# Even mixer's loop: another order of the mLSTM and LRU operations on VectorE and ScalarE

## What was changed

The operations stay the same ones; their order on two engines and the place of some waits change.

- DVE: before, a turn ran scaled input (t-1), LRU taps (t), scans and LRU output (t-1), mLSTM taps (t). After, it runs LRU taps (t), scaled input and scans (t-1), mLSTM taps (t), and then the LRU output (t-1): add, times gelu, high part, low part.
- ACT: before, a turn ran tanh, silu, exp and tanh of the decay, a split, q, k, v copies, sqrt, gelu. After, it runs silu, tanh, q, k, v copies, the split, exp and tanh of the decay; sqrt and gelu of turn t-1 stand behind the lum copy of turn t, and those of the last turn behind the loop.
- PE: the wait for the last LRU output stands in front of the first and the last tile of the first early output projection that read it.

```diff
+                    def y_b(k):
+                        if f == 0 and k in (0, KD - 1):
+                            pe.wait_ge(mix_done, KD - (k == 0))
+                        return yhB[:, k, :]
+
+                    proj(bank, KD, sl(EV_F[f]), y_b, lambda k: ylB[:, k, :])
...
                     if h == 0:
-                        pe.wait_ge(mix_done, KD)
                         pe.wait_ge(z_done, 2)
                         early_out(0, 0)
...
+                def decay_root(t):
+                    act.wait_ge(lw_done, 2 * t + 2)
+                    act.activation(th[:, 0, :, :], th[:, 0, :, :], ACT.Sqrt, scale=0.25).then_inc(lsq_done, 1)
+                    used(sl(EV_G(t)))
+                    act.activation(lgl[:], ps[:, 2, :], ACT.Gelu_apprx_tanh).then_inc(gelu_done, 1)
+
+                def decay(t):
+                    act.wait_ge(lt_done, 4 * t + 2)
...
+                        act.activation(la[:, d, :], th[:, 0, d, :], ACT.Exp,
...
+                        act.activation(th[:, 0, d, :], th[:, 0, d, :], ACT.Tanh,
...
                     act.activation(lum[:, :, 2:2 + L], seqs(ps[:, 1, :]), ACT.Copy).then_inc(lu_ev, 1)
+                    if t >= 1:
+                        decay_root(t - 1)
                     split(KD, sl(EV_G(t)))
...
                     split(KD, sl(EV_U(t + 1)))
 
+                    act.wait_ge(c_lin, t + 1)
+                    if t >= 1:
+                        act.wait_ge(k_mm, t)
+                    act.activation(seqs(cc[:]), cv[:], ACT.Silu, bias=vc("ml_cb", t)).then_inc(c_done, 1)
                     if t >= 1:
                         act.wait_ge(mix_done, t)
                     for g in range(2):
...
                             act.activation(th[:, g, d, :], ps[:, (3, 4, 5, 7)[2 * g + d], :], ACT.Tanh, scale=0.5,
                                            bias=hbias[:, (2 * g + d) * KD + t:(2 * g + d) * KD + t + 1]).then_inc(lt_done, 1)
-                    act.wait_ge(c_lin, t + 1)
-                    if t >= 1:
-                        act.wait_ge(k_mm, t)
-                    act.activation(seqs(cc[:]), cv[:], ACT.Silu, bias=vc("ml_cb", t)).then_inc(c_done, 1)
-
-                    act.wait_ge(lt_done, 4 * t + 2)
...
-                    split(KD, sl(EV_M(t + 1)))
+
                     act.wait_ge(q_mm, t + 1)
                     act.activation(q_all[:, t, :], ps[:, 3, :], ACT.Copy).then_inc(q_ev, 1)
...
                     act.activation(vf[:], ps[:, 5, :], ACT.Copy).then_inc(v_ev, 1)
-
-                    act.wait_ge(lw_done, 2 * t + 2)
-                    act.activation(th[:, 0, :, :], th[:, 0, :, :], ACT.Sqrt, scale=0.25).then_inc(lsq_done, 1)
-                    used(sl(EV_G(t)))
-                    act.activation(lgl[:], ps[:, 2, :], ACT.Gelu_apprx_tanh).then_inc(gelu_done, 1)
+                    split(KD, sl(EV_M(t + 1)))
+                    decay(t)
...
                 v_turned(KD - 1)
+                decay_root(KD - 1)
...
                     step(ins)
+
+                def recurrent_out(t):
                     step(dve.tensor_tensor(ix[:, 0, :], ix[:, 0, :], ix[:, 1, :], ALU.add))
...
                     if t >= 1:
-                        scaled_input(t - 1)
                         dve.wait_ge(lg_mm, 4 * t)
                     dve.wait_ge(lu_ev, t + 1)
                     conv(lum, lx, "lru_cw", "lru_cb", t).then_inc(lx_done, 1)
                     if t >= 1:
+                        scaled_input(t - 1)
                         scans(t - 1)
                         dve.wait_ge(c_done, t)
                     dve.wait_ge(u_ev, t + 1)
                     conv(um, cv, "ml_cw", None, t).then_inc(c_lin, 1)
+                    if t >= 1:
+                        recurrent_out(t - 1)
                     dve.wait_ge(lt_done, 4 * t + 4)
...
                 scans(KD - 1)
+                recurrent_out(KD - 1)
```

More of the change, by code:

```diff
@@ L566, in early_out @@
                 def early_out(f, bank):
-                    proj(bank, KD, sl(EV_F[f]), lambda k: yhB[:, k, :], lambda k: ylB[:, k, :])
+                    def y_b(k):
[3 more added lines that the diff above has]
+                    proj(bank, KD, sl(EV_F[f]), y_b, lambda k: ylB[:, k, :])
                 pe.wait_ge(vt_ev, KD)
@@ L895, in v_turned @@
                     act.activation(vT[:, :, m * P:(m + 1) * P], blocks(ps[:, 7, :]), ACT.Copy).then_inc(vt_ev, 1)
+                def decay_root(t):
[5 more added lines that the diff above has]
+                    act.wait_ge(lt_done, 4 * t + 2)
+                    for d in range(2):
+                        act.activation(la[:, d, :], th[:, 0, d, :], ACT.Exp,
+                                       scale=sp[:, 1, d * KD + t:d * KD + t + 1],
+                                       bias=sp[:, 1, d * KD + t:d * KD + t + 1]).then_inc(la_done, 1)
+                    act.wait_ge(la_done, 2 * t + 2)
+                    for d in range(2):
+                        act.activation(th[:, 0, d, :], th[:, 0, d, :], ACT.Tanh,
+                                       scale=sp[:, 2, d * KD + t:d * KD + t + 1],
+                                       bias=sp[:, 2, d * KD + t:d * KD + t + 1]).then_inc(lw_done, 1)
                 for t in range(KD):
```

## What the kernel has to compute

```python
def mlstm_mixer(u, z, ...):
    c = jax.nn.silu(dw_conv(u, conv_w, conv_b))     # 4 taps along the sequence
    q = blockdiag(c, wq); k = blockdiag(c, wk) / math.sqrt(ML_DH); v = blockdiag(u, wv)
    qkv = jnp.concatenate([q, k, v], axis=-1)       # the gates come from qkv, then the chunkwise mLSTM
    ...
def rglru_direction(x, w_a, b_a, w_x, b_x, lam):    # run forward and backward
    r = jax.nn.sigmoid(blocks(x, w_a) + b_a); i = jax.nn.sigmoid(blocks(x, w_x) + b_x)
    log_a = -LRU_C * r * jax.nn.softplus(-lam)
    a = jnp.exp(log_a)
    b = jnp.sqrt(-jnp.expm1(2.0 * log_a)) * i * x
    _, h = lax.associative_scan(_linear_combine, (a, b), axis=1)
def rglru_mixer(u, g, ...):
    x = dw_conv(u, conv_w, conv_b)                  # 4 taps
    return (h_f + h_b) * jax.nn.gelu(g)
def even_mixer(x, w_in, w_out, ...):
    u_m, z_m, u_r, g_r = _split(x @ w_in, EVEN_SIZES)
    return jnp.concatenate([mlstm(u_m, z_m), rglru(u_r, g_r)], axis=-1) @ w_out
```

## Where the time went without the edit

| | |
|---|---|
| time, median of 3 runs | 2727.81 us (2727.29 to 2730.49) |
| profiled execution: its own time, its span | 2732.62 us, 2730.8 us |
| busy share of the span | PE 95%, DVE 46%, POOL 38%, ACT 32% |
| the loop: first and last lum copy (L903) | start at 397.0 and 588.2 us |

### One profiled run, no edit

The page is one execution under the profiler, slowest core; times in us unless marked ns, Lnnn a source line. Parts: engine busy times, 40 slices in busy tenths (PEclk is TensorE's granted clock), DMA queues, the critical chain, the costliest instruction groups (busy, mean ns, idle before and its releaser), DMA issues.

```text
span 2730.8 us, 31691 instructions
## 1 busy us (share of the span) xinstructions
PE 2582.5 (95%) x11232; PEld 2067.1 (76%) x11232; DVE 1249.5 (46%) x1375; ACT 886.8 (32%) x1073; POOL 1027.2 (38%) x423
## 2 busy tenths in 40 slices
PE   8999999988999999999999998988879989899997
PEld 6888867766766888887888867777767768688886
DVE  3332356756647333234332346666653344433324
ACT  3222147573333222123222134444433231322212
POOL 5444442221224444444444442222223333444442
PEclk9999999998999999999999999998989999999999
DMA  4323221211112333322233221111112222232322
GB/s 144 100 92 107 96 70 59 68 49 39 47 55 69 100 93 99 102 90 76 93 100 99 95 83 62 62 46 61 54 47 71 75 69 79 77 99 95 106 96 73
DMA packets 61435, 218.27 MB, mean 80 GB/s; under 512 B 10781, under 2 KB 10781, under 8 KB 61249
## 3 DMA queue, kind: packets, MB, share of 16 engines
q1 hardware_dynamic: 60944, 216.03, 24.4%
q0 software_dynamic: 432, 1.45, 0.1%
HBM read 215.36 MB, written 2.10 MB: 80 GB/s over the span
## 4 chain that ended last, share of the span: by engine, by line
PE 64%; issue 19%; DVE 8%; ACT 4%; POOL 4%; DMA 0%; POOLq 0%; SPq 0%; DVEq 0%; ACTq 0%
PE ps L417 20%; PE ps L415 20%; PE ps L416 20%; POOL sb_wl L358 3%; DVE sb_lx L1315 1%; DVE sb_x L1255 1%; DVE sb_x L1272 1%; DVE sb_rec L1435 1%; POOL sb_xl L377 1%; ACT sb_th L921 0%; PE ps L632 0%; ACT sb_la L930 0%; DVE sb_x L1259 0%; PE ps L460 0%; DVE sb_th L1343 0%
## 5 line engine op out<-in xcount | busy, mean ns | idle before, releaser
L358 POOL TENSOR_TENSOR sb_wl<-sb_raw,sb_wh 128x1024 fp32r<-128x1024 f32 (+1 forms) x376 | 974.6, 2592 | 1639.1 <-ACT sb_wh L818 1639.1
L415 PE MATMUL ps<-sb_xh,sb_wh 128*128 128x512 f32 x2240 | 910.0, 406 | 47.0 <-ACT sb_xh L875 25.5
L417 PE MATMUL ps<-sb_xl,sb_wh 128*128 128x512 f32 x2240 | 891.2, 398 | 4.3 <-POOL sb_xl L377 2.6
L416 PE MATMUL ps<-sb_xh,sb_wl 128*128 128x512 f32 x2240 | 887.6, 396 | 0.0
L818 ACT ACTIVATE sb_wh<-sb_raw 128x1024 fp32r<-128x1024 f32 (+1 forms) x376 | 418.7, 1114 | 1343.2 <-PE ps L417 1340.5
L415 PEld LDWEIGHTS ps<-sb_xh,sb_wh 128*128 128x128 f32 x2240 | 431.2, 193 | 149.6 <-issue 61.4
L417 PEld LDWEIGHTS ps<-sb_xl,sb_wh 128*128 128x128 f32 x2240 | 428.3, 191 | 114.2 <-POOL sb_xl L377 21.4
L416 PEld LDWEIGHTS ps<-sb_xh,sb_wl 128*128 128x128 f32 x2240 | 431.0, 192 | 95.1 <-issue 7.2
L1185 DVE SCALAR_TENSOR_TENSOR sb_hf<-sb_sg,ps 128x512 f32<-128x512 f32 x88 | 60.5, 688 | 594.4 <-PE ps L417 594.4
L415 PE MATMUL ps<-sb_hh,sb_wh 128*128 128x512 f32 x704 | 275.5, 391 | 0.0
L417 PE MATMUL ps<-sb_hl,sb_wh 128*128 128x512 f32 x704 | 273.9, 389 | 0.0
(11 more groups left out here) (285 smaller groups left out, 2373.2 us busy)
## 6 DMA issues: line engine op xcount, KB each, us to landing
sb_raw<-w_in SPq DMA_DIRECT2D x176, 512.0 KB, 3.4
sb_raw<-w_out SPq DMA_DIRECT2D x64, 704.0 KB, 4.0
sb_raw<-w_od SPq DMA_DIRECT2D x72, 512.0 KB, 3.4
sb_raw<-w_ev SPq DMA_DIRECT2D x40, 512.0 KB, 3.4
sb_raw<-w_odo SPq DMA_DIRECT2D x16, 512.0 KB, 3.5
sb_raw<-w_evo SPq DMA_DIRECT2D x8, 512.0 KB, 3.4
sb_x<-x_in SPq DMA_DIRECT2D x8, 256.0 KB, 8.4
out<-sb_x SPq DMA_DIRECT2D x8, 256.0 KB, 2.0
```

Source lines behind the costliest of these rows:

```text
L358: pool.tensor_tensor(wl[:, sl.par, 0:n], raw[:, sl.par, 0:n], wh[:, sl.par, 0:n].bitcast(F32), ALU.subtract).then_inc(lo_done, 1)
L415: pe.matmul(out, w_h, rh(k), start=start and k == 0, stop=False)
L416: pe.matmul(out, w_l, rh(k), start=False, stop=False)
L417: mm = pe.matmul(out, w_h, rl(k), start=False, stop=stop and k == kt - 1)
```

## Expected

The even mixer's loop was taken as bound by a nearly full TensorE, with the path to q making it wait. Loop -8.4 us, start +1, behind the loop net +1: about -6, 2722 us, range 2713 to 2733.

## On the chip

About level: a run takes 0.2% more time than it did.

| | before | after |
|---|---|---|
| median time | 2729.54 us (22 runs, 2720.42 to 2733.68) | 2733.60 us (22 runs, 2729.34 to 2737.25) |
| ratio to before, 95% interval | | 1.002, 1.0011 to 1.0028 |
| profiled execution: its own time, its span | 2732.62, 2730.8 us | 2734.61, 2732.8 us |

The account below looks back on a forecast made before the run.

Parts of the forecast that it names:

- The hole before q could be closed: Even mixer's loop: TensorE stands still 2.33 us before q, 6 times, 10.4 us in all; some 16 us can be won.
- The new path is 1.2 us shorter in each turn: Last M matmul through um copy, mLSTM taps, LRU's last operations and tanh to q: 10.2 us against 11.4.
- The first turn as model for the others: Um copy to end of mLSTM taps takes 5.6 us, read from the loop's first turn, undisturbed by the LRU.
- The stalled add: LRU's add on DVE took 2.68 us beside GpSimd's operation instead of 0.69; cited for scans being held up likewise.
- Seven turns at 28.1 us: The saving of 1.2 us was counted in each of 7 turns of the even mixer's loop, -8.4 us.
- Start and end cost about +2: First turn's tanh load before q, +1; after the loop sqrt, gelu and loads before the gate rows, net +1.
- The strongest way to the other side: Scans held up by GpSimd push taps 1.5 us or more each turn; loop gains nothing, 2734; no separate chance given.
- the later start: First turn's tanh table load now stands before q in the even mixer's loop, +1 us.
- All ways to a slower kernel together: Every outcome in which the changed kernel is slower, chance 0.13, against faster 0.48 and same 0.39.
- One more condition: ACT in the loop: if tanh needs no load after silu, or it runs ahead of its wait, about 2714 us.

## Afterwards

### Why the prediction was wrong

The forecast was 6 us faster. The kernel became about 4 us slower (2729.54 to 2733.60, ratio 1.0011 to 1.0028). The main cause is that the reordered loop, which was to give 8.4 us, gave 0.2: the mLSTM taps, which q waits for, stand behind the LRU's scans now, and GpSimd's weight operation held up two of the four scans in each turn by 2.1 us each. What made the kernel slower lies, as far as the runs show, behind the loop. The last turn's sqrt and gelu, moved in front of the gate rows (16 small matmuls), left TensorE idle for 5.4 us, and the stretch from the last q to the last gate operation grew by 2.2 us. With that idle time filled by matmuls whose result nobody uses, the ratio to before was 0.9999.

- *The hole before q could be closed.* TensorE waited 2.3 us in front of a late turn's q. That reading held: TensorE's own work is 25.5 us in a turn at full clock. With GpSimd's operation cut to an eighth in the changed loop, the turns at full clock took 25.49 us and first q to last q fell from 193.33 to 183.65 us.
- *The new path is 1.2 us shorter in each turn.* Its length from the um copy to q was put at 10.2 us against 11.4 before. (Its terms add up to 10.1, and the two rows named for the 11.4 give 11.23, 538.06 to 549.29; the difference stays.) It measured 10.8 (564.87 to 575.66), and the steady turn went from 28.10 to 27.67. The sum was off in three places. The taps do not begin 0.75 us after the um copy, as in the first turn, but 4.56 us after it: the scans stand in front of them now, and the scans were held up (+3.8). The taps themselves then met no GpSimd operation, 2.33 us instead of 4.30 (-2.0). And tanh needs no table load behind silu (-1.28). Together +0.5, most of the 0.6 between 10.2 and 10.8.
- *The first turn as model for the others.* This is the step that failed. From the um copy to the end of the taps the sum took 5.6 us, as in the first turn; in a steady turn it measured 7.4. The first turn has no scans of a turn before, so its taps had DVE free. The stalled add (2.68 instead of 0.69 us) was known and told that GpSimd's operation can hold up a DVE operation beside it. GpSimd's start times had to be laid beside the new order: with sqrt and gelu ahead of the split for G, GpSimd's operation begins where the first scan begins, and the one for U, behind the um copy, hits the last scan. The page "SBUF — State Buffer" of the Trainium skill, section "SBUF: two separate sides", states that a DVE operation with two SBUF inputs and a GpSimd operation that reads SBUF take a shared pair of ports by an exclusive lock, held for the whole instruction. The trace agrees: a scan that began at 562.70, beside a GpSimd operation from 562.57 to 564.96, took 2.80 us, and 0.66 without one.
- *Seven turns at 28.1 us.* One late turn was taken for all. The first turns of before took 25.50 and 27.46 us; the first is TensorE's own work and left nothing to win. After, they took 27.44 and 27.52. Five turns gained 2.2 us together, the first two lost 2.0: -0.2 us for the loop, not -8.4.
- *Start and end cost about +2.* In sum that was right, in parts not: the first q came no later (14.9 us after the first lum copy in both), and the end grew from 33.27 to 35.46 us. With the last turn alone put back into the old order, the end was 33.50 us and the kernel took 2730.63 us (ratio 1.0000 to 1.0025, which by itself does not set it apart from the changed kernel). With sqrt and gelu of the last turn alone moved in the old kernel, the end was 39.64 us and the ratio 1.0031 (1.0018 to 1.0044).
- *What the sum had no term for.* TensorE's clock. The gate rows ran at a granted clock of 0.50 and took 3.57 us. The gap did not lower the clock there: it had fallen ahead of the gap and stayed, and the rows of before ran at 0.50 too, in 3.25 us. With TensorE kept at work through the gap, the rows took 1.91 us at full clock, and the ratio to before was 0.9999 (0.9989 to 1.0009). The page "TensorE: Matmul & The Clock Gate" of the Trainium skill, Part 1, says that a block sets the clock by how busy the engine has been lately; these runs agree in that the clock stood at 0.50 behind the gap and at 1.00 where the gap was filled. The heads took 237.15 instead of 234.27 us, with a granted clock of 0.83 instead of 0.96 from 680 to 700 us, and 232.40 with the gap filled. That the gap lowers the clock in the heads is not shown: with sqrt and gelu of the last turn alone moved in the old kernel TensorE was idle for 5.05 us and the heads took 234.16; with GpSimd's operation cut short it was idle for 6.9 us and they took 232.48; and three profiles of the kernel before have 234.27, 232.50 and 234.28. That filling the gap gives the time back is shown by the timed executions; in which stretch most of it comes back stays open.

The strongest way to the other side was named: scans held up, taps pushed by more than 1.5 us, and a longer tail, 2734 us. It is what happened, but for the later start. All ways to a slower kernel together were given a chance of 0.13, although the stalled add was part of the argument. That 2734 lies so near the measured 2733.60 is in part luck: it stood for 6 us more than a kernel before of 2728, and the change cost 4. One more condition came true without its effect: tanh needed no load behind silu, which was to bring about 2714, but the scans took more than the load gave.

### What to carry to other kernels

Where two engines hold each other up through a shared resource, a reordering moves the collision rather than removing it: lay the other engine's start times beside the new order before pricing an operation at its undisturbed length. A first turn without the work of a turn before is no model of a steady turn. And work moved behind a loop is to be followed to what waits for it there: here it left TensorE idle for 5.4 us, and filling that brought the ratio from 1.002 to 0.9999. Before a stretch is said to have become slower, it is to be read in several profiles of the unchanged kernel: the heads alone differed by 1.8 us among three of them.

### What the runs showed of the hardware that was not expected

- A scan on DVE waits for a GpSimd operation in full: 2.80 us beside one of 2.39 us that began 0.13 us earlier, 0.66 alone.
- Tanh ran without a table load behind silu and behind gelu, while silu needed one of 1.28 us behind either of gelu and tanh. A steady turn has four loads in both orders; the new order saves the one of the first turn's tanh (1072 ACT instructions in the span instead of 1073).
- The time in which TensorE's own work fills a turn depends on the granted clock: 25.5 us at 1.00 and 27.1 at 0.94, in the changed loop with GpSimd's operation cut short. The loop of the kernel before ran in turns of 27.09 us, too, in one of four profiles with that loop, against 28.1 in most turns of the others; there TensorE was busy throughout at 0.94, the um copy came when the LRU's output was nearly done, and GpSimd's operation behind it met the taps instead of the add.
- The granted clock fell while TensorE was at work, and not only in gaps: to 0.55 from 608 to 612 us in the changed kernel, with TensorE busy for 3.75 of the 4 us.
